# The gate z of heads 0 to 2 made late in its head, in slots 67 to 76 in place of 25 to 43

## The edit

For heads 0 to 2 the four groups of z are issued in slots 67, 70, 73 and 76 of the head; head 3 keeps slots 25, 31, 37 and 43. Within the slot the place is the same: one quarter of the matmuls after the slot's projection step, one quarter after the update of the state, the other half after a level of the inverse. The waits that guard bank 7 between the convolution and z follow. The load of the next head's z weights moves from slot 46 of the head before to slot 4 of the head itself. The arithmetic is the same.

```diff
@@ -411,7 +411,7 @@
         convs = [i for i in range(NPB) if i != QL]
 
         LN, RROW = 45, 49
-        ZG = {25: 0, 31: 1, 37: 2, 43: 3}
+        ZG = [{67: 0, 70: 1, 73: 2, 76: 3}] * 3 + [{25: 0, 31: 1, 37: 2, 43: 3}]
         TT = {13: 0, 16: 1, 19: 2, 22: 3}
         TY = {12: 0, 13: 1, 15: 2, 18: 3}
 
@@ -620,12 +620,12 @@
                 if h and ci >= 1:
                     pe.wait_ge(*silu.at(h, convs[ci - 1]))
                 elif h >= 2:
-                    pe.wait_ge(*silu.at(h - 1, VL))
+                    pe.wait_ge(*z_ok.at(h - 2, 3))
                 s = 3 * (x + 1) + 1
                 if h and s in TT and h >= 2:
                     pe.wait_ge(*y_ok.at(h - 2, TT[s]))
-                if h and s in ZG:
-                    pe.wait_ge(*z_ok.at(h - 1, ZG[s]))
+                if h and s in ZG[h - 1]:
+                    pe.wait_ge(*z_ok.at(h - 1, ZG[h - 1][s]))
                 if h and s == RROW:
                     pe.wait_ge(*rrow.at(h))
             taps = list(conv_taps(t, n))
@@ -670,14 +670,15 @@
 
         def pe_z(pe, h, s, js):
 
-            g = ZG[s]
+            g = ZG[h][s]
             bk = banks[7] if h < 3 else banks[6]
             if js[0] == 0:
                 if g == 0:
                     pe.wait_ge(*d_wqk[3].at(h))
                 if h < 3:
-                    x = s // 3 - 2
-                    pe.wait_ge(*silu.at(h + 1, x if is_conv(x) else x - 1))
+                    pe.wait_ge(*silu.at(h + 1, min(s // 3 - 2, VL)))
+                    if g:
+                        pe.wait_ge(*z_ok.at(h, g - 1))
                 elif g:
                     pe.wait_ge(*z_ok.at(h, g - 1))
                 else:
@@ -732,7 +733,7 @@
                 pe_post(pe, sl["h"] + 1, x)
 
         def pe_gates(pe, sl, js):
-            if sl["rel"] in ZG:
+            if sl["rel"] in ZG[sl["h"]]:
                 pe_z(pe, sl["h"], sl["rel"], js)
 
         def pe_slot0(pe, sl):
@@ -947,7 +948,7 @@
                 elif q == 8:
                     pe.wait_ge(*mod.at("sc2"))
                 elif q == 0:
-                    pe.wait_ge(*silu.at(3, VL))
+                    pe.wait_ge(*z_ok.at(2, 3))
             for k in (2 * x + y,):
                 if q < 8:
                     m = pe.matmul(banks[7][0:2, 0:256], scv[:, k, :], adr[q % 2][:, k, :], k == 0, k == 7)
@@ -1395,7 +1396,7 @@
             act_group(act, sl, 4)
             if h < 3 and i < NPB:
                 act_u(act, h + 1, i)
-            if s in ZG:
+            if s in ZG[h]:
                 act_z(act, h, s)
             act_squares(act, sl)
             if h and s in TT:
@@ -2206,8 +2207,8 @@
 
         def pool_slot1(pool, sl):
             h, s = sl["h"], sl["rel"]
-            if h < 3 and s == 46:
-                pool_weights(pool, h + 1, 3)
+            if h and s == 4:
+                pool_weights(pool, h, 3)
             if h == 3 and s == 46:
                 pool.wait_ge(*zp.at(3, 3))
                 pool.dma_start(rwk[:, :, 0:256], wv[:, :, 2576:2832]).then_inc(*d_rwk.dma())
```

## The computation

```python
qkv_a, z, ab, rq, rk, rv, rg = jnp.split(p, splits, axis=-1)
qkv_a = ... short_conv(...)                 # centred conv of 5 taps, then silu
...
o_f = gated_delta_rule(q, k, v, g_f, jax.nn.sigmoid(b_f))
o_b = to_bwd(gated_delta_rule(...))
o_gdn = rms_norm(o_f + o_b, gdn_norm_g) * jax.nn.silu(z.reshape(b, tl, N_HEADS_GDN, HEAD_DIM))
```

## Where the time went without the edit

| | before |
|---|---|
| time, median of 3 runs | 1774.55 us |
| time of the profiled execution | 1769.26 us |
| its span, slowest core | 1767.6 us |
| spans of the 8 cores | 1758.8 to 1767.6 us |
| TensorE matmul busy | 1568.9 us (89%) |
| VectorE busy | 1010.6 us (57%) |
| ScalarE busy | 816.1 us (46%) |
| GpSimd busy | 563.5 us (32%) |
| first and last zs written | 277.0 and 844.2 us |

### One profiled run, no edit

The page is one execution under the profiler, slowest core; times in us unless marked ns, Lnnn a source line. Parts: engine busy times, 40 slices in busy tenths (PEclk is TensorE's granted clock), DMA queues, the critical chain, the costliest instruction groups (busy, mean ns, idle before and its releaser), DMA issues. The chain is left out here.

```text
span 1767.6 us, 35645 instructions; the slowest of 8 cores (1758.8 to 1767.6 us)
## 1 busy us (share of the span) xinstructions
PE 1568.9 (89%) x14174; PEld 993.2 (56%) x14174; DVE 1010.6 (57%) x2653; ACT 816.1 (46%) x2255; POOL 563.5 (32%) x760
## 2 busy tenths in 40 slices
PE   6447989999999999899987987977889999999998
PEld 1444567666766676655766866864434444444443
DVE  0442267898788878866774685687444223232222
ACT  1763445666566656643354373266332333242211
POOL 0021243344335432422234776674111111121110
PEclk9657999999999999899987999998999999999999
DMA  9750100100010000133622011332999598688691
GB/s 280 228 141 5 13 8 8 14 8 2 7 14 8 2 2 8 34 113 103 152 60 28 10 17 25 120 61 36 213 210 185 113 125 120 125 114 119 98 117 48
DMA packets 155620, 136.66 MB, mean 77 GB/s; under 512 B 22208, under 2 KB 138560, under 8 KB 155456
## 3 DMA queue, kind: packets, MB, share of 16 engines
q0 software_dynamic: 117808, 55.68, 25.9%
q1 hardware_dynamic: 37648, 78.70, 13.5%
HBM read 181.65 MB, written 8.39 MB: 108 GB/s over the span
## 5 line engine op out<-in xcount | busy, mean ns | idle before, releaser
L137 DVE CAST_PREDICATED yT<-lm,bank 128x256 bf16<-128x256 uint8 (+1 forms) x728 | 280.3, 408 | 111.2 <-PE bank L106 109.2
L106 PE MATMUL bank<-yT,hT 128*128 128x512 bf16 x1408 | 310.6, 382 | 9.6 <-DMA hT<-w_fi 7.8
L106 PEld LDWEIGHTS bank<-yT,hT 128*128 128x128 bf16 x1408 | 137.7, 98 | 175.9 <-issue 15.8
L146 POOL DMA_DIRECT2D hT<-w_fi x88 | 77.9, 890 | 403.0 <-PE bank L106 403.0
L106 PE MATMUL bank<-hT,wqk 128*128 128x512 bf16 (+2 forms) x736 | 200.4, 368 | 1.2 <-ACT Lrow L115 1.2
L115 ACT CAST Xs<-bank 128x128 bf16<-128x128 f32 x624 | 143.7, 271 | 50.1 <-PE bank L106 43.6
L106 PEld LDWEIGHTS bank<-yT,Xs 128*128 128x128 bf16 x1248 | 106.7, 98 | 102.9 <-ACT Xs L115 58.6
L106 PE MATMUL bank<-yT,Xs 128*128 128x64 bf16 x1248 | 146.3, 196 | 14.6 <-ACT Xs L115 13.1
L121 POOL TENSOR_TENSOR Ks<-ktg,neG 128x256 bf16<-128x256 bf16 x104 | 63.7, 612 | 298.4 <-DVE ktg L118 293.7
L112 ACT ACTIVATE sg<-bank 128x512 bf16<-128x512 f32 x88 | 52.5, 597 | 221.9 <-PE bank L106 221.7
L121 DVE TENSOR_TENSOR hT<-bank,sg 128x512 bf16<-128x512 f32 x64 | 44.2, 691 | 172.3 <-PE bank L106 145.3
(11 more groups left out here) (254 smaller groups left out, 3370.6 us busy)
## 6 DMA issues: line engine op xcount, KB each, us to landing
hT<-w_fi POOLq DMA_DIRECT2D x88, 512.0 KB, 10.0
xt<-xs SPq DMA_DIRECT2D x34, 512.0 KB, 6.7
ob<-w_fo SPq DMA_DIRECT2D x22, 512.0 KB, 8.0
kT<-ada_w SPq DMA_DIRECT2D x8, 1024.0 KB, 5.2
vtok<-ada_w SPq DMA_DIRECT2D x8, 1024.0 KB, 5.2
out<-ob SPq DMA_DIRECT2D x16, 512.0 KB, 2.8
adw<-ada_w SPq DMA_DIRECT2D x2, 2048.0 KB, 13.4
yT<-ada_w SPq DMA_DIRECT2D x2, 2048.0 KB, 22.1
```

What stands on the lines that cost most here:

```text
L106: return self.carry(self.real.matmul(out, lhsT, rhs, start=start, stop=stop)) if self.real else Nothing()
L137: return self.carry(self.real.copy_predicated(out, mask, data)) if self.real else Nothing()
L146: return self.real.dma_start(out=out, in_=in_)
```

## Forecast, written ahead of the run

It took TensorE to bound the slots where z stood, VectorE and the exchange between engines the last slots. Gaining 2 us per head, 6 over three heads, plus 2 from the clock made 8: 1774.55 - 8 = about 1767 us, range 1754 to 1779.

## Timing with the edit

Run time stayed within half a per cent, up by 0.43%.

The changed kernel is slower: 1780.11 us (median) against 1772.7 us of the kernel before, a ratio of 1.0043 with a 95% interval of 1.003 to 1.0057, so about 7.6 us. Some executions of either kernel, with a lower clock on one die, take 2 to 8% longer; the ratio leaves them out (the medians of the others are 1779.2 and 1771.6 us).

A forecast was written before the change was run, and what follows sets the result against it.

The forecast's parts named there:

- The return: Slots where z stood, heads 0 to 2: TensorE still leads without z, 7 us saved of 9.1 in each head.
- busy 48.83 of 50 us: TensorE's matmuls from 270 to 320 us, at full clock, where z stood: TensorE was said to set the pace.
- some 41 us: Matmul time kept by the slots where z stood once z is gone, against 36.5 us of VectorE.
- The cost: Last slots: 9.1 us of matmuls into 3.1 us of gaps, 2.8 us more on VectorE; 5 us lost per head.
- 20.09 of 22 us: VectorE's busy time from 370 to 392 us; VectorE and the exchange between engines were said to set the pace.
- The clock: Slots 67 to 76: more matmuls may shorten dips of the granted clock, worth 2 us at most.
- The way to the other side: Last slots: VectorE limit, bank 7 held, late tanh and zs write; 3.5 us a group, 14 us lost per head, about 1795 us.

## Review

### Why the prediction was wrong

The forecast was 1767 us, 8 us faster, with 1754 to 1779 as its range; the kernel became 7.6 us slower and took 1780.11 us. The chance of 0.95 for "within 2%" was well placed, the direction was not. Point by point:

**The main cause of the outcome.** A z group costs 1.28 us in slots 25 to 43 and 1.73 us in slots 67 and 70, 1.37 us in slots 73 and 76. What makes the late place dearer is not TensorE's work: with 28 of the 32 matmuls of a group left out the early slots gained 1.10 us a group and the late ones 1.03 (slots 67 and 70) and 0.78 (slots 73 and 76). It is the tanh and VectorE's 0.69 us write of zs: cut to 16 of 512 columns they gave 0.15 us a group early, but 0.63 and 0.67 us late. That is 2.0 us a head more, and the cheaper matmuls give 0.8 us back. In the last slots a step of the recurrence stands in two of three slots, against one of three in slots 25 to 46, and the tanh and the write stand ahead of it. With the two moved behind the next step, and nothing left out, slots 73 to 79 fell from 14.18 to 12.86 us, as far as with the short operations (12.85 us); 0.6 us of it came back in slots 1 to 13 of each of the heads 1 and 2. For the two groups of slots 67 and 70 the mechanism is open. In slots 68 and 71 the convolution waits 0.5 us each for zs, while the same guard of bank 7 shows no wait for the early groups. But in slots 67 to 73 VectorE was busy 11.51 of 11.87 us in the kernel before, and with 4 matmuls a group the stretch grew by 1.40 us, the time of two writes. So there the write can cost by VectorE's time alone; moving it was not tried.

The other part of the outcome is TensorE's clock, 2.7 us over the three heads in the traced executions, told below.

**The return: 7 us saved of 9.1 us of z matmuls in each head.** The step that failed by size: slots 25 to 46 gave back 5.12 us, and slots 46 to 58 took 0.17 of them. The 9.1 us were the busy time of 128 matmuls, 71 ns each, and that holds each burst's run-out. In the trace of the changed kernel 16 z matmuls take 1.06 us from the first start to the last end and one takes 0.22 us, so they start every (1.06 - 0.22) / 15 = 0.056 us, and a group takes 1.8 us of TensorE's time, not 2.3. The Trainium skill, "TensorE: Matmul & The Clock Gate", section "Back-to-back issue gap", gives about 56 ns for 128 columns by its formula for the isolated gap, and the trace agrees; its 81 ns for a stream in which each matmul has its own weight load is not borne out by these rows, whose matmuls have one each. Of the 1.8 us only 1.28 were on the path: "busy 48.83 of 50 us" did not mean that TensorE set the pace alone. In the same slots without z it was busy 42.63 of 45.56 us, and 4 matmuls a group in place of 32 took it to 43.98 of 46.28. The forecast's "some 41 us" of matmul time without z does not follow from its rows either: 48.83 - 9.1 is 39.7.

**The cost: 5 us lost per head in the last slots.** The second step, off in the same direction: 6.2 us at full clock, and 7.1 us with the clock. The forecast called VectorE the limit from its 20.09 of 22 us, and then set engine times beside each other: 9.1 us of matmuls against 3.1 us of gaps, and 2.8 us of writes. These come to 6.0 and 2.8 us, not to the 5 that it counted. Measured, 28 of 32 matmuls a group cost 3.6 us a head, and the tanh and the write 2.6 us. The size of the second is near the forecast's, but in slots 73 to 79 not for its reason: VectorE's idle time went up there, from 1.60 to 2.72 us, and TensorE's from 2.06 to 3.13. The limit was the loop from TensorE through ScalarE and VectorE back to TensorE, and the tanh and the write cost by where they stand in the order. Slots 67 to 73, where VectorE was busy 97% of the time, may be as the forecast had them.

**The clock: more matmuls may shorten its dips, worth 2 us at most.** The forecast's sum took the 2 us in full; they came the wrong way. In slots 73 to 79 19 of 24 stretches (three heads, eight cores) ran below full clock for more than 1 us, against 10 of 24 before, and they cost more, so that this took 0.8 us a core before and 3.5 us after: 2.7 us lost. Slots 1 to 13 of the next heads gave back 0.1 us. What the runs show is the price: 1.5 us for each such stretch, against 0.6 before. The count is of one traced execution of each kernel and varies. It was 16 and 18 of 24 in the two kernels with z early and pieces cut out, whose slots 73 to 79 are those of the kernel before, and 11, 9 and 6 of 24 in the three with all matmuls late and the tanh or the write moved or cut. With 10 stretches, as before, the loss would be an estimated 10 x (1.5 - 0.6) / 8 = 1.1 us a core. That the dips fall there more often is not shown.

**The terms of the miss.** From 8 us gained to 6.5 us lost within the heads are some 14.5 us: 5.6 by the return (3 x 1.9), 0.5 by slots 46 to 58, which the forecast put at nothing, 3.6 by the cost at full clock (3 x 1.2), and 4.7 by the clock. Why slots 46 to 58 take 0.17 us more stays open.

**The way to the other side.** The forecast also said how the kernel could become slower. It named the right mechanism for slots 73 to 79 (a late tanh and write delay what follows), the wait for bank 7 between convolution blocks, which is there, and a price of 3.5 us a group, 1795 us. The price was 1.55 us a group at full clock. The sum came out on the wrong side because the return was taken from busy time, and the cost neither from that nor from the chain that sets the pace.

### What to carry to other kernels

Side work moved into slots where an engine idles is not free when what the recurrence needs next stands behind it: look in the trace for what that is, and put the side work's short operations on the other engines behind it. Price matmuls by the distance between their starts, not by busy time, and read the return of a removal from what the stretch does without them. A stretch in which every engine idles a little, as slots 73 to 79 here, can be a sensitive one: there a chain through all of them was the limit.

### What the runs showed of the hardware that was not expected

A dip of the clock of about the same size has very different prices. In slots 73 to 79 a granted clock of 0.86 (12.04 us on core 5 against 11.44 at full clock) cost the kernel before 0.6 us. Here is that stretch of core 5 in three parts:

```profile
552.07:556.00 3.93, 2.94 (x47) 2.24 (x45) 3.93 (x15) 2.39 (x11) 1.53 (x3) 1.00 0.67 64
556.00:560.00 4.00, 3.42 (x41) 2.68 (x41) 2.93 (x11) 2.27 (x10) 1.07 (x3) 0.62 0.01 4
560.00:564.11 4.11, 3.53 (x52) 2.56 (x49) 3.21 (x13) 2.65 (x12) 2.96 (x6) 0.95 0.00 0
```

The clock fell to its lower level, 1.2 GHz, after a part in which TensorE was busy 2.94 of 3.93 us. With all the z matmuls in the stretch a granted clock of 0.89 cost 1.3 us (15.49 against 14.17 in the kernel after), and 0.88 cost 1.6 us with tanh and write cut (14.45 against 12.85), but 0.87 cost only 0.4 us where z had 4 matmuls a group (13.04 against 12.62). In all four kernels with the full matmuls late, a stretch with 0.88 or 0.89 cost 1.2 to 1.6 us; before, one with 0.86 cost 0.4 to 0.6. So the half clock is dear where the block of matmuls stands. That the block is worked off at half speed while the rest of such a slot is mostly waiting is my reading of it, not shown.
